# Narrow projections of a hybrid decoder trunk as column tiles that are summed by a pick matrix, and gate rows as products of two 64-row tiles

### Which function is being tuned?

```python
def forgetting_attention(u, w_in, b_f, q_gain, k_gain, w_o):
    proj = u @ w_in                                   # 3 * 1024 + 16 columns
    ...
    log_f = jax.nn.log_sigmoid((proj[..., 3 * hd:] + b_f).astype(jnp.float32))   # forget gate
    cum = jnp.cumsum(log_f, axis=1)
    ...

def nsa_attention(u, kv, cos, sin, w_in, b_gate, q_gain, w_o):
    proj = u @ w_in                                   # 1024 + 48 columns
    ...
    gates = jax.nn.sigmoid(proj[..., hd:] + b_gate).reshape(B, S, N_HEADS_B, 3)  # head gates
    ...
    o = gates[..., 0:1] * o_cmp + gates[..., 1:2] * o_sel + gates[..., 2:3] * o_win
    return o.reshape(B, S, hd) @ w_o

def moe_ffn(u, w_router, b_router, w_eg, w_eu, w_ed, w_sg, w_su, w_sd):
    scores = jax.nn.sigmoid(jnp.matmul(h, w_router, preferred_element_type=jnp.float32))  # 64 columns
    _, top_e = lax.top_k(scores + b_router.astype(jnp.float32), TOP_K)
    ...

def reference(...):
    for layer in range(DEPTH):
        ada = cond @ w_ada[layer] + b_ada[layer]
        sh_m, sc_m, g_m, sh_f, sc_f, g_f = jnp.split(ada, 6, axis=-1)
        u = modulate(rmsnorm(h, norm_mix[layer]), sh_m, sc_m)
        ...
        h = h + g_m[:, None, :] * mix                 # g_m and g_f: the gate rows
        u = modulate(rmsnorm(h, norm_ffn[layer]), sh_f, sc_f)
        h = h + g_f[:, None, :] * moe_ffn(u, ...)
```

### What does the change do?

The narrow projections no longer accumulate in one PSUM region. Product k writes the column tile k mod 2 (64 columns: router, head gates padded from 48) or k mod 4 (32 columns: forget gate padded from 16), so that consecutive products use different columns of the array and different PSUM partitions. ScalarE copies the partial sums of all tiles as they are, and a product with a pick matrix (of_halves or of_tiles: ones where the row's tile position is the column) adds the tiles and turns them to rows in one step. The curves come behind that: the router's sigmoid acts on the token rows, and so do the forget gate's bias, exponential and logarithm; the head gates are first summed without turning, then go through the sigmoid, and are turned as before. The gate rows' diagonals are folded to 64 columns, partitions 0 to 63 hold the even half of each block and 64 to 127 the odd half, and the two halves are multiplied as two 64-row tiles into two PSUM banks, from which ScalarE puts the row together.

```diff
@@ -232,17 +233,17 @@
         gain_kb = sb("gain_kb", [P, 3, DH])
-        bias_f = sb("bias_f", [H, 1])
+        bias_f = sb("bias_f", [P, H])
         bias_gate = sb("bias_gate", [3 * H, 1])
...
         pe = sb("pe", [P, 2, DH])
-        w_gates = sb("w_gates", [P, KC, 3 * H])
-        w_forget = sb("w_forget", [P, KC, H])
+        w_gates = sb("w_gates", [P, KC, N_EXP])
+        w_forget = sb("w_forget", [P, KC, 2 * H])
         partition_no = sb("partition_no", [P, 1])
...
         gates = sb("gates", [P, NT, 3 * H])
-        narrow_T = sb("narrow_T", [N_EXP, SEQ])
+        narrow_T = sb("narrow_T", [P, SEQ])
         small = sb("small", [P, 96])
...
@@ -277,7 +278,7 @@
 
-        gate_diag = cut(S0 + 2048, [KC, P])
+        gate_diag = cut(S0 + 2048, [KC, DH])
         vector_biases = columns[:, 0:VECTORS * KC].rearrange("p (v k) -> p v k", v=VECTORS)
...
@@ -508,12 +510,24 @@
 
-        def pe_narrow(pe_, w, bank, lhs, columns, turned, step_ready=None):
+        def pe_narrow(pe_, w, bank, lhs, columns, out, step_ready=None):
+            tiles = P // columns
             for k in range(KC):
...
                     step_ready(k)
-                mm = pe_.matmul(PS[0:columns, bank, 0:SEQ], w[:, k, :], lhs[:, k, :], start=(k == 0), stop=(k == KC - 1))
-            mm.then_inc(turned, 1)
+                i = columns * (k % tiles)
+                mm = pe_.matmul(PS[i:i + columns, bank, 0:SEQ], w[:, k, :], lhs[:, k, :],
+                                start=(k < tiles), stop=(k >= KC - tiles), skip_group_check=True)
+            mm.then_inc(out, 1)
+
+        def act_copy_narrow(done, bank, copied):
+            done(done.eng.activation(narrow_T[:, :], PS[:, bank, 0:SEQ], ACT.Copy), copied)
+
+
+        def pe_sum_tiles_to_rows(pe_, pick, rows):
+            for t in range(NT):
+                mm = pe_.matmul(rows[:, t, :], narrow_T[:, t * P:(t + 1) * P], pick, start=True, stop=True)
+            return mm
 
...
@@ -594,22 +608,23 @@
         def dve_gate_diag(done, i):
-            done(done.eng.tensor_tensor(gate_diag, ident[:, :].unsqueeze(1).to_broadcast([P, KC, P]),
-                                        vectors[:, GATES[i], :].unsqueeze(2).to_broadcast([P, KC, P]), ALU.mult),
+            done(done.eng.tensor_tensor(gate_diag, of_halves[:, :].unsqueeze(1).to_broadcast([P, KC, DH]),
+                                        vectors[:, GATES[i], :].unsqueeze(2).to_broadcast([P, KC, DH]), ALU.mult),
                  gate_diag_ready)
...
             for half in range(2):
-                mm = pe_.matmul(PS[:, 4 * (i % 2) + half, :], ones[:, :],
-                                gate_diag[:, 4 * half:4 * half + 4, :].rearrange("p k c -> p (k c)"),
-                                start=True, stop=True)
+                rows = slice(half * DH, (half + 1) * DH)
+                mm = pe_.matmul(PS[:, 4 * (i % 2) + half, :], ones[rows, :],
+                                gate_diag[rows].rearrange("p k c -> p (k c)"), start=True, stop=True)
             mm.then_inc(gate_out, 1)
...
             done.eng.wait_ge(gate_out, i + 1)
-            done(done.eng.activation(gate_row[:, :], PS[:, 4 * (i % 2):4 * (i % 2) + 2, :].rearrange("p b c -> p (b c)"),
+            done(done.eng.activation(gate_row[:, :].rearrange("p (k b c) -> p b k c", b=2, c=DH),
+                                     PS[:, 4 * (i % 2):4 * (i % 2) + 2, :].rearrange("p b (k c) -> p b k c", c=DH),
                                      ACT.Copy), gate_ready)
...
@@ -1001,8 +1016,8 @@
             mm.then_inc(routing["u_turned"], 1)
-            pe_.wait_ge(routing["sigmoids"], layer + 1)
-            pe_narrow_rows(pe_, narrow_T[E64, :], scores_ps).then_inc(routing["scores_ready"], 1)
+            pe_.wait_ge(routing["router_copied"], layer + 1)
+            pe_sum_tiles_to_rows(pe_, of_halves[:, :], router_ps).then_inc(routing["router_turned"], 1)
             pe_gate(pe_, 2 * layer + 1)
...
@@ -1142,7 +1156,9 @@
             act.wait_ge(routing["router_out"], layer + 1)
-            done(act.activation(narrow_T[E64, :], PS[E64, Y0, 0:SEQ], ACT.Sigmoid), routing["sigmoids"])
+            act_copy_narrow(done, Y0, routing["router_copied"])
+            act.wait_ge(routing["router_turned"], layer + 1)
+            done(act.activation(all_scores, router_ps, ACT.Sigmoid), routing["scores_ready"])
             act.wait_ge(routing["u_turned"], layer + 1)
...
@@ -1194,11 +1210,11 @@
             for t in range(NT):
-                done(dve.tensor_tensor(chosen_by[:, t, :], scores_ps[:, t, :], bias_router[:, layer, :], ALU.add))
+                done(dve.tensor_tensor(chosen_by[:, t, :], all_scores[:, t, :], bias_router[:, layer, :], ALU.add))
                 done(dve.max(top8[:, t, :], chosen_by[:, t, :]))
...
             done(dve.tensor_tensor(routed, replaced, chosen_by, ALU.not_equal), routing["mask_ready"])
-            done(dve.tensor_tensor(scores, scores_ps, routed, ALU.mult), routing["raw_scores_read"])
+            done(dve.tensor_tensor(scores, all_scores, routed, ALU.mult))
             done(dve.tensor_reduce(rsum, scores, AX.X, ALU.add))
...
@@ -1442,6 +1458,10 @@
                                     pattern=[[-36, G], [-16, 2], [-1, NB]], channel_multiplier=1))
+            done(pool.memset(of_halves[:, :], 0.0))
+            for row in range(0, P, DH):
+                done(pool.affine_select(out=of_halves[:, :], in_=of_halves[:, :], compare_op=ALU.not_equal, fill=1.0,
+                                        base=-row, pattern=[[-1, DH]], channel_multiplier=1))
             done(pool.memset(row_of_pair[:, :], 0.0))
...
@@ -1526,27 +1546,27 @@
             pe_.wait_ge(forget_loaded, 16)
-            pe_narrow(pe_, w_forget, 6, uT, H, sem("forget_out"), modulated_step(pe_, "mix0"))
+            pe_narrow(pe_, w_forget, 6, uT, 2 * H, forget_products, modulated_step(pe_, "mix0"))
 
             def forget_turn():
-                pe_.wait_ge(sem("logf_ready"), 1)
-                pe_narrow_rows(pe_, logits_f, narrow_rows(6, SEQ, H)).then_inc(sem("logf_turned"), 1)
+                pe_.wait_ge(forget_curves, 1)
+                pe_sum_tiles_to_rows(pe_, of_tiles[:, :], narrow_rows(6, SEQ, H)).then_inc(forget_products, 1)
 
...
                 sums = narrow_rows(6, SEQ + NT * H, H)
-                pe_.wait_ge(sem("logf_copied"), 1)
+                pe_.wait_ge(forget_rows, 3)
                 pe_.wait_ge(consts, 1)
...
                 pe_.matmul(sums[:, 1, :], ones[:, :], lf[:, 0, :], start=True, stop=False)
-                pe_.matmul(sums[:, 1, :], upto[:, :], lf[:, 1, :], start=False, stop=True).then_inc(sem("cum_out"), 1)
-
-            def forget_rows():
-                pe_.wait_ge(sem("cum_ready"), 1)
+                pe_.matmul(sums[:, 1, :], upto[:, :], lf[:, 1, :], start=False, stop=True).then_inc(forget_products, 1)
+
+            def forget_turn_rows():
+                pe_.wait_ge(forget_rows, 4)
                 for i, rows in enumerate((cum, cum_keys)):
...
                         mm = pe_.transpose(PS[:, 6, i * SEQ + t * P:i * SEQ + (t + 1) * P], rows[:, t, :], ident[:, :])
-                mm.then_inc(sem("cum_turned"), 1)
+                mm.then_inc(forget_products, 1)
 
...
@@ -1571,14 +1591,14 @@
                     turn_unit(j - 1)
-                if j == 2:
+                if j == 0:
                     forget_turn()
+                elif j == 2:
+                    forget_sums()
                 elif j == 3:
-                    forget_sums()
-                elif j == 4:
-                    forget_rows()
+                    forget_turn_rows()
             pe_ada_columns(pe_, 1)
-            pe_.wait_ge(sem("forget_rows_ready"), 1)
+            pe_.wait_ge(forget_rows, 5)
             pe_.wait_ge(sem("fox_copied"), 8)
...
@@ -1715,8 +1735,11 @@
             pe_.wait_ge(sem("kcz_ready"), 2)
-            pe_narrow(pe_, w_gates, 6, u_queries, 3 * H, sem("gates_out"))
+            pe_narrow(pe_, w_gates, 6, u_queries, N_EXP, sem("gates_out"))
             turn_rotated(2)
+            pe_.wait_ge(sem("gates_copied"), 1)
+            pe_.matmul(PS[0:3 * H, 6, SEQ:2 * SEQ], of_halves[:, 0:3 * H], narrow_T[:, :], start=True, stop=True,
+                       skip_group_check=True).then_inc(sem("gates_out"), 1)
 
...
@@ -1830,6 +1853,8 @@
             act_modulate(done, "mix0", OF_LAYER[0] + SH_M)
+            act.wait_ge(forget_products, 1)
+            act_copy_narrow(done, 6, forget_curves)
             copied = sem("fox_copied")
...
@@ -1950,9 +1975,11 @@
             act.wait_ge(sem("gates_out"), 1)
-            done(act.activation(narrow_T[0:3 * H, :], PS[0:3 * H, 6, 0:SEQ], ACT.Sigmoid, bias=bias_gate[:, :]),
+            act_copy_narrow(done, 6, sem("gates_copied"))
+            copy_rotated(2)
+            act.wait_ge(sem("gates_out"), 2)
+            done(act.activation(narrow_T[0:3 * H, :], PS[0:3 * H, 6, SEQ:2 * SEQ], ACT.Sigmoid, bias=bias_gate[:, :]),
                  sem("gates_active"))
```

(60 more changed lines are left out.)

### What did one profiled run look like?

How to read it: one execution, slowest core, us unless ns; L and a number is a source line. 1 busy time by engine, 2 the same in 40 slices (tenths; PEclk the granted TensorE clock), 3 DMA queues, 4 the chain that set the end, 5 groups by cost and what they waited for, 6 DMA issues and landing times.

```text
span 1432.0 us, 20559 instructions
## 1 busy us (share of the span) xinstructions
PE 1383.3 (97%) x8361; PEld 792.2 (55%) x8361; DVE 321.0 (22%) x776; ACT 267.2 (19%) x531; POOL 31.5 (2%) x79
## 2 busy tenths in 40 slices
PE   5999999999999999999989989999999999999997
PEld 2777866455544444444458868854554444444442
DVE  1330523111011111111133477241010111111111
ACT  2211513111011111111033365231101111111100
POOL 5000000000100000000000000000010000000000
PEclk9999999999999999999999989999999999999999
DMA  9999299899999999999998500149999999999996
GB/s 375 414 420 421 122 371 400 351 393 421 364 420 421 421 421 420 421 422 420 421 417 321 232 30 2 66 181 381 420 370 408 420 421 422 420 421 421 421 420 278
DMA packets 71599, 512.30 MB, mean 358 GB/s; under 512 B 8240, under 2 KB 8432, under 8 KB 9552
## 3 DMA queue, kind: packets, MB, share of 16 engines
q1 hardware_dynamic: 70560, 509.64, 86.6%
q0 software_dynamic: 800, 1.25, 0.3%
q10 hardware_dynamic: 144, 0.08, 0.0%
HBM read 509.89 MB, written 1.05 MB: 357 GB/s over the span
## 4 chain that ended last, share of the span: by engine, by line
PE 90%; DMA 5%; DVE 3%; ACT 1%; issue 1%; SPq 0%; DVEq 0%; ACTq 0%
PE PS L932 23%; PE PS L922 13%; PE PS L940 12%; PE PS L536 12%; PE PS L956 11%; DMA ring<-in_w_exp 4%; PE PS L563 3%; PE PS L691 2%; PE PS L968 2%; PE PS L1804 1%; DMA ring<-in_w_ada_units 1%; PE PS L515 1%; PE PS L547 1%; PE PS L977 1%; PE PS L648 1%; PE PS L672 1%
## 5 line engine op out<-in xcount | busy, mean ns | idle before, releaser
L932 PE MATMUL PS<-ring,scratch 128*32 128x512 f32 (+2 forms) x2176 | 355.6, 597 | 7.3 <-DMA ring<-in_w_exp 5.8
L932 PEld LDWEIGHTS PS<-ring,scratch 128*32 128x32 f32 (+2 forms) x2176 | 111.6, 123 | 244.0 <-issue 242.2
L922 PEld LDWEIGHTS PS<-scratch,u 128*128 128x128 f32 x1600 | 183.0, 192 | 38.7 <-issue 36.8
L922 PE MATMUL PS<-scratch,u 128*128 128x128 f32 x1600 | 192.5, 278 | 1.4 <-ACT scratch L1156 1.4
L940 PE MATMUL PS<-ring,scratch 128*32 128x512 f32 (+2 forms) x1088 | 182.2, 596 | 2.6 <-DMA ring<-in_w_exp 1.4
L956 PE MATMUL PS<-scratch 128*128 128x512 f32 x384 | 172.7, 592 | 0.0
L1292 DVE TENSOR_TENSOR scratch<-PS,gate_row 128x512 f32<-128x512 f32 x100 | 69.2, 692 | 461.8 <-PE PS L940 461.8
L536 PE MATMUL PS<-ring,uT 128*128 128x256 f32 x672 | 150.4, 383 | 0.0
L1164 ACT ACTIVATE scratch<-PS 128x256 f32<-128x256 f32 x50 | 19.2, 384 | 675.4 <-PE PS L932 675.4
L536 PEld LDWEIGHTS PS<-ring,uT 128*128 128x128 f32 x672 | 127.1, 191 | 22.6 <-issue 5.0
L940 PEld LDWEIGHTS PS<-ring,scratch 128*32 128x32 f32 (+2 forms) x1088 | 52.6, 122 | 122.6 <-issue 120.9
(11 more groups left out here) (332 smaller groups left out, 854.4 us busy)
## 6 DMA issues: line engine op xcount, KB each, us to landing
ring<-in_w_exp SPq DMA_DIRECT2D x384, 1024.0 KB, 16.7
ring<-in_w_ada_units SPq DMA_DIRECT2D x56, 1024.0 KB, 17.8
ring<-in_w_in_a_units SPq DMA_DIRECT2D x12, 1024.0 KB, 26.8
ring<-in_w_cmp_units SPq DMA_DIRECT2D x8, 1024.0 KB, 27.0
ring<-in_w_sh_units SPq DMA_DIRECT2D x6, 1024.0 KB, 13.5
ring<-in_w_kv_b_units SPq DMA_DIRECT2D x6, 1024.0 KB, 22.6
ring<-in_w_o_a_units SPq DMA_DIRECT2D x4, 1024.0 KB, 12.4
ring<-in_w_in_b_units SPq DMA_DIRECT2D x4, 1024.0 KB, 10.8
```

What stands on the lines that cost most here:

```text
L922: mm = pe_.matmul(PS[:, bank, i * w:(i + 1) * w], u[:, t, k * P:(k + 1) * P], hot[:, t, :], start=(t == 0), stop=(t == NT - 1))
L932: mm = pe_.matmul(PS[places, GU, :], x[:, kk, places], gate_and_up, start=(kk == 0), stop=(kk == KC - 1))
```

### How long did it take before?

| | us |
|---|---|
| median of 3 timed runs | 1431.17 |
| lowest and highest | 1430.2, 1432.47 |
| span of the profiled execution | 1432.0 |
| TensorE busy in it | 1383.3 (97%) |
| VectorE busy | 321.0 (22%) |
| ScalarE busy | 267.2 (19%) |
| chain that ended last, by engine | PE 90%, DMA 5%, DVE 3%, ACT 1%, issue 1% |

### What did the forecast say?

In the changed stages the chain of waits was taken to run almost wholly through TensorE, with transfers standing still in attention and routing. Terms -1.5 - 1.7 + 0.1 - 0.9 = -4.0 us gave 1427.2 us, between 1424.2 and 1430.6.

### Faster or slower?

New time over old: 1.0037, so close to no change.

The changed kernel takes 1437.78 us (median of 20 executions, 1430.88 to 1453.14); the kernel before takes 1432.15 us beside it (20 executions, 1429.2 to 1439.09). The ratio is 1.0037, with a 95% interval of 1.002 to 1.0053: slower by 0.37%. The single executions spread more than twice as wide as before (22.3 us against 9.9), and they go with the mean granted clock of TensorE (its share of full speed): 1430.9 to 1433.3 us at 0.988 to 0.993, but 1444.6 to 1453.1 us at 0.974 to 0.982 (correlation -0.95 over the 20). Two executions count as slow and stay out of the ratios: the longest of these, 1453.14 us, and one of the kernel before beside the experiments, 2709.15 us.

The account below looks back on a forecast made before the run.

Parts of the forecast that it names:

- The routers' chain: Routers of both layers: two tiles save 1.3 and 1.8 us, exposed load and sigmoid cost 1.6; net +0.3 and -0.2 us.
- The exposed load: Routers: the sigmoid's table load, 1.28 us, moves behind the turn onto the chain; with sigmoid and handover 1.6 us.
- The gates of the expert layers: Gate row products of the two expert layers: they run under VectorE's ranking, so halving them gains 0.
- The forget gate: Forget gate product, begun at 30.83: four column tiles, held by ScalarE's operand writes, end near 32.9 not 34.4, -1.5 us.
- The gate rows of the mixing layers: Gate rows of the two mixing layers: two row tiles side by side halve the products' 1.72 us, -0.85 us twice.
- The head gates: Head gates: product falls from 3.65 to 1.85 us, with 0.4 for the sum and a short copy wait, -0.9 us.
- The tiles overlap: Narrow products: column tiles overlap; sixteen products of 32 columns took 1.07 us, sixteen undivided 3.61 to 3.65.
- The strongest way to the other side: Tiles don't overlap: routers +3.2 us, head gates +0.7, only gate rows gain, -1.7; 1433.4 us; chance of slower 0.11.

### Why was the prediction wrong?

The forecast was 1427.2 us, 4.0 us faster; measured was 1437.78 beside 1432.15, 5.6 us slower.

**The step that failed** is the one on the routers. It priced their change as a length of the chain of waits, +0.3 us in layer 0 and -0.2 in layer 1, and had no term for what TensorE's longer standstill does to its clock. With the routers' change alone on the kernel before, the time rose by 9.7 us.

**The main cause** is the change of the two routers, and in it TensorE's clock. The router's sigmoid now acts on the turned rows, so its table load and itself stand on the chain between TensorE's turn and VectorE's choice of the best 8. TensorE has nothing to do meanwhile: in the profiled execution it stood still for 2.7 us in each layer, where it had waited 0.2. Behind that its granted clock was 0.60 and 0.86, and the way from the first ranking step to the first expert product took 15.5 and 11.8 us and not 10.6. With the routers' change alone on the kernel before, the time was 1442.3 us beside 1432.6 (ratio 1.006, 1.003 to 1.009); with a useless second gate product put into the standstill of that kernel it took 1437.4 us on another chip (ratio 1.0025, 1.0002 to 1.0047), and that way was at full clock and took 10.6 us in both layers again. Work was added and the way became shorter: the loss of 13.3 against 10.6 us was the clock's. The sizes fit: 9.7 us for the routers by the medians, or 8.6 by the ratio, less the 3.3 us by which the other parts shorten the chain (below), would be +5.3 to +6.4, and +5.6 was measured. For the whole change this is an argument and not a test: with the gate product done four times in it, or with its routers as before, six executions each gave no verdict.

The times of all kernels follow the clock alike. In a fit over the 101 executions that have a mean clock on record, with one slope and an offset for each kernel, 0.001 less of clock goes with 1.1 us more. By this fit, an estimate, all at a mean clock of 0.990, the kernel before would take 1434.6 us, the changed one 1433.2, the routers' change alone 1436.4, and the same with the second gate product 1437.4. So at an equal clock the changed kernel would be 1.4 us faster, and what made it slower is its mean clock of 0.985, against 0.991 of the kernel before (33 executions beside the experiments). By the same estimate the second gate product won nothing but clock.

The Trainium skill, "TensorE: Matmul & The Clock Gate", section "Part 1: The HAM clock gate", says that the array's clock is gated by how busy it has been, down to 1.2 GHz when idle. The traces agree so far: in the three kernels with a wait of 1.45 us or more for the choice, a spell at half clock begins 0.3 to 2.8 us behind the end of the wait, in both layers.

The steps of the forecast, one by one:

- **The routers' chain, +0.3 and -0.2 us.** This step failed, by the 9.7 us above. As a length it was nearly right. From the start of the router product to the first ranking step it took 7.29 and 6.21 us, before 6.80 and 5.94: +0.5 and +0.3. The exposed load was foreseen and rightly priced: brought ahead of the product, it made the way 1.3 us shorter in each layer. The tiles saved 1.3 us in layer 0, as forecast, and 1.5 in layer 1 where 1.8 was, and the product that sums and turns took 0.41 us where the transposes took 0.28. What was missing is what came behind the first ranking step, at a lower clock: with the routers' change alone, 2.7 us in each layer. The Trainium skill, "ScalarE: Activation LUTs", section "What ACT_TABLE_LOAD costs", gives about 1283 ns for the load itself, and every load of these traces shows 1.28 us.
- **The gates of the expert layers "run under VectorE's ranking: 0".** On the chain this was right: halving that product freed no time there. It did lengthen the standstill, as the product fills a part of TensorE's wait: 2.7 us with it halved, 2.0 with it undivided and the routers changed. By itself it is not the cause. With the routers as before and the halved product the wait was 1.2 us and the way behind it stayed at 10.6 us and full clock; with the routers changed and the undivided product 2.7 us were lost in each layer. With the halved product done four times over in the whole change, the way was 10.6 us at full clock in both layers, though the median, 1436.4 us over six executions, decides nothing.
- **The forget gate, -1.5 us.** Right, and close. From product to projection it took 3.55 us before; 2.28 in the profiled execution, which was at half clock there, and 1.83 at full clock in the trace with the table loaded ahead. The gain of 1.3 was lost again in the profiled execution, as half the clock lasted until 36 us; that spell began ahead of the first changed product, so it can't be laid to the change.
- **The gate rows of the mixing layers, -0.85 us each.** The four 64-row products took 1.06 us on the chain in place of 1.72: -0.66 each. Done four times over, the product was busy for 3.70 us and once for 1.13, so each further round took 0.86 us ((3.70 - 1.13) / 3), where the undivided one took 1.71 (3.65 - 1.94, twice less once): the halves do overlap.
- **The head gates, -0.9 us.** From the product to VectorE's copy of the gates it took 9.70 us, before 10.44: -0.74. Nearly right.
- **The tiles overlap.** Right: eight products of 64 columns in two tiles ended 1.3 us sooner than in one.
- **The strongest way to the other side** was sought in tiles that don't overlap, at 1433.4 us. The side was right and the mechanism was not: the tiles did overlap, and the time came out 4 us above it. The clock was no part of it.

With these lengths the sum without the clock is -1.3 - 1.3 + 0.8 - 0.7, about -2.5 us. Single executions hint at such gains: with the routers as before one took 1425.3 us, and with the table ahead and the gate product doubled one took 1423.1, both at a mean clock of 0.996. Of 54 executions of the kernel before none was below 1429.2, but none whose clock is on record was above 0.994 either. No median shows the gain.

**What stays open.** First, what exactly in the routing brings the spell. Standing still is part of it, since work put there took it away in two kernels; but with the table ahead and the gate product doubled, TensorE waited only 0.6 us for the choice and the clock still fell for 3.4 us in both layers, while with the undivided router product a wait of 1.2 us did no harm. So something else counts too. The two kernels differ in what TensorE did ahead of the wait, in the router product above all (2.35 us and 3.64), but no run changes that alone. And with the routers changed and the gate product done twice, a spell of 3.4 us lay ahead of the wait in layer 1, on the router product itself. Second, the attention of layer 1: half-clock spells of 6.8 to 17.1 us stand there in all eight traces, at differing places, and by one trace a kernel it can't be said whether the change made them longer (13.7 us in all before, 27.4 after, 6.8 to 24.0 in the other six). Third, the rest of the change: with the routers as before the kernel took 1434.6 us (ratio 1.0001, 0.9963 to 1.0039), an interval that reaches the whole change's 1.0037. Why the other parts' 3.3 us are not seen in that median is not settled, beyond its mean clock of 0.988 against 0.990 on that chip.

### What carries over to other kernels?

Before a chain of waits through other engines is made longer, or a product that lies under their work is shortened, look at what TensorE does until that work ends. If it stands still, price the clock behind it too: here, behind 2.0 us of standstill, the way took 2.7 us more in each layer, at a mean clock of 0.74. When a curve is moved behind a turn, its table load moves with it, so load the table ahead; and then look at the granted clock in the windows behind, as the load ahead shortened the chain by 1.3 us and the windows behind were still 1.5 us longer than at full clock. Where single executions spread, list them beside their mean clock before any difference of a few us is explained by the instructions.

### What did the runs show of the hardware that was not expected?

- A kernel with useless products was faster: 1.7 us more work on TensorE in each of two places, and 1437.4 us in place of 1442.3, on two chips where the kernel before took 1432.1 and 1432.6. Behind both places the clock was full and not at 0.74.
- The same program lasted between 1430.9 and 1449.7 us, with mean granted clocks from 0.993 to 0.976 (once 1453.1 at 0.974). Where TensorE is nearly always busy, most of what half the clock can cost is lost: a window of 13.3 us at 0.74 holds 6.9 us at half clock (2 x 0.26 x 13.3), which can cost 3.5 us at most, and was 2.7 us longer.
- After a spell had begun, TensorE's being busy did not end it soon: in the stretch from 244 to 262 us it was busy for 16.9 of 18 us, at a clock of 0.53.
